# A decoder step with PEER: a quarter of one tile's value columns gathered by index, peer_v loaded in halves, sample dots spread over three engines

## The chip, the core and the metric

The kernel runs on 1 core of one Trainium2 chip. The metric is the device time of one execution in microseconds (us). The kernel before took 2538.61 us, the median of 3 runs (2535.29 to 2541.30).

## The reference, cut to what matters

One layer of a hybrid decoder: RMSNorm, an input projection into an mLSTM and an S5 group, an output projection, then a PEER feed-forward, then a gated projection. It is done for 256 prompt tokens and 32 sample tokens (8 requests of 4) with the same float32 weights. The change is in the PEER part:

```python
# T tokens, 8 heads, top 16 of 128*128 = 16384 experts each; U, V: (16384, 2048)
idx = e1 * PEER_KEYS + e2                 # (T, 8, 16): 128 experts a token
g = jax.nn.softmax(vs, axis=-1)
ub = jnp.take(U, ib, axis=0)
act = jax.nn.gelu(jnp.einsum('thkd,td->thk', ub, xb)) * gb
vb = jnp.take(V, ib, axis=0)
return jnp.einsum('thk,thkd->td', act, vb)
```

So every token has 128 pairs (expert, weight), and its output is the sum of 128 weighted rows of V, each 2048 columns wide.

## The kernel before, in words

Everything up to PEER (projections, mLSTM, S5) is left alone but for names of semaphores. In PEER the tokens lie in three tiles: prompt tokens 0 to 127, prompt tokens 128 to 255, and the 32 sample tokens, whose 128 pairs are spread over 128 partitions as 4 head groups by 32 tokens, with 32 pairs in each partition.

First every prompt token's U rows are gathered by indirect DMAs from GpSimd's queue (`gather`, L1082), one row per partition at a time, and VectorE makes the dots (L1337). Then the weights of the two prompt tiles are spread by one-hot matmuls (L1175) into `dense`, [128 keys, 128 blocks, 256 tokens].

**The value stage** (called so below) is the loop over PK = 128 blocks b. A block is 128 rows of peer_v, 2048 columns, 1 MB, loaded whole by SyncE's queue into `natural[b % 2]` (`sp_peer`, L1073). For exactness the product is made of three float32r products: high parts of V and of the weights, and their remainders.

- ScalarE (`act_peer`, L1304 to L1320) makes `vh`, the high part of V, in two column halves (hf = 0, 1; L1318), and the high part of the weights of the next block (L1307). The copy of a half waits until TensorE is done with the same half of the block before (`v_done`).
- VectorE (`dve_peer`, L1459 to L1471) makes `act_l` (L1460) at the head of the block and the two halves of `vl` (L1464). `vl_done` is also what lets SyncE's queue load block b + 2 over block b.
- TensorE (`tile`, L1191 to L1207) does for each half, for both prompt tiles i and both 512-column banks c: weight high and weight low by `vh` (L1200, 8 matmuls), then weight high by `vl` (L1205, 4 matmuls). That is 24 matmuls of 512 columns a block. Prompt tile 1 accumulates in banks 4 to 7, tile 0 in 0 to 3.

**The sample tokens** go beside that loop: `sample_dot(j)` for j = 0 to 31 on VectorE (L1446, a fused multiply and sum over 2048 columns) in every second block, b = 1, 3, ..., 63; the gelu on ScalarE at b = 70; `gated(2)` on VectorE at b = 72; `sample_add(j)` on VectorE (L1454, L1456) in blocks 74 to 105. Their rows, 128 of 8 KB a time, come through two buffers `srow[0]` and `srow[1]` by indirect DMAs (L1117) that GpSimd's queue issues, each when the use of the buffer before it is over.

What sets the order: each engine's instructions are in the order of the program, written out by hand, and each queue waits in order. `o.settle()` makes VectorE wait for its own earlier results before it goes on.

After the loop the sums are copied from PSUM (`otok`, L1474 for tile 1), turned, and added to the residual; then comes the tail (the gated projection and the final norm).

Of the kernel before, what the change touches and what calls it, by code (L numbers as in the profile page):

```python
# [107 lines left out]
def build(nc, ins, outs):  # L108
    ctx = ExitStack()
    with ctx:  # L110
# [341 lines left out]
        def dve_s5_setup(v, o):  # L452
# [4 lines left out]
            v.wait_ge(sem("dt_ready"), 1)  # L457
# [16 lines left out]
            o.do(v.tensor_scalar(th, th, 3.1415925, -3.1415925, ALU.min, ALU.max), sem("theta_ready"))  # L474
# [12 lines left out]
            v.wait_ge(sem("trig_ready"), 1)  # L487
# [22 lines left out]
            o.do(v.tensor_tensor(fim, fim, t, ALU.mult), sem("abf_rows"))  # L510

            v.wait_ge(sem("gate_done"), 1)
            v.wait_ge(sem("vec_in"), 16 * 9)
            o.do(v.tensor_scalar(rows8, ps[5][0:8, 0:T], gb8[:, 0:1], None, ALU.add), sem("gate_copied"))
            v.wait_ge(sem("abf_done"), 1)
            o.do(v.tensor_copy(abT, ps[4][:, 0:4 * NJ].rearrange("p (a b) -> p a b", a=4)), sem("abf_copied"))
# [45 lines left out]
        def dve_s5_scan(v, o):  # L562
            o.settle()
            v.wait_ge(sem("s0_copied"), 1)
# [494 lines left out]
        otok = wk(19700, 2, D)  # L1059
        COLS = [slice(0, P), slice(P, 2 * P), slice(2 * P, NI)]  # L1060

        def sp_peer(sp):

            sp.wait_ge(sem("q_used"), 4 * KD)
            sp.dma_start(keyn, ins["peer_keys"][0].rearrange("h c k d -> k (h c) d")).then_inc(sem("key_in"), 16)

            for s in range(2):
                sp.wait_ge(sem("dot_done"), NG - NG % NR + s - (NR if NG % NR <= s else 0) + 1)
                sp.dma_start(natural[s], v_v[:, s, :]).then_inc(sem(f"v_in{s}"), 16)
            with sp.Fori(1, PK // 2) as i:  # L1070
                for s in range(2):
                    sp.wait_ge(sem("vl_done"), i * 4 + (2 * s - 2))
                    sp.dma_start(natural[s], v_v[:, ds(i * 2 + s, 1), :].rearrange("a b d -> a (b d)")).then_inc(  # L1073
                        sem(f"v_in{s}"), 16)

        def pool_peer(pool):
# [34 lines left out]
            for half, (table, done) in enumerate(((u_rows, "s_dot"), (v_rows, "s_added"))):  # L1111
                for j in range(NS_):
                    if j >= 2:
                        pool.wait_ge(sem(done), j - 1)
                    elif half:
                        pool.wait_ge(sem("s_dot"), NS_ - 1 + j)
                    pool.indirect_dma_start(srow[j % 2], None, table,  # L1117
                                            bass.IndirectOffsetOnAxis(ap=idx[:, NG + j:NG + j + 1], axis=0)).then_inc(
                        sem(f"s_in{j % 2}"), 16)

        def pe_peer(pe):
# [69 lines left out]
            def tile(b, slot, first, last):  # L1191
                for hf in range(2):
# [10 lines left out]
                    for i in range(2):  # L1203
                        for c in range(2):
# [12 lines left out]
            pe.wait_ge(sem("s_added"), NS_)  # L1217
# [11 lines left out]
        def act_peer(act, o):  # L1229
# [30 lines left out]
            def softmax_exp(i, groups):  # L1260
                act.wait_ge(sem("idx_ready"), groups)
                o.do(act.activation(gt[:, COLS[i]], gt[:, COLS[i]], ACT.Exp), sem("vexp_ready"))

            def values(i):
                act.wait_ge(sem("dot_done"), P * (i + 1))
                o.do(act.activation(val[:, COLS[i]], val[:, COLS[i]], ACT.Gelu_apprx_tanh), sem("gelu_done"))  # L1266
# [43 lines left out]
            for b in range(PK):  # L1310
                if b == 70:
                    act.wait_ge(sem("s_dot"), NS_)
                    o.do(act.activation(val[:, COLS[2]], val[:, COLS[2]], ACT.Gelu_apprx_tanh), sem("gelu_done"))
# [11 lines left out]
        def dve_peer(v, o):  # L1325
# [60 lines left out]
            def softmax(i):  # L1386
# [4 lines left out]
                v.wait_ge(sem("vexp_ready"), i + 1)  # L1391
# [6 lines left out]
            def gated(i):  # L1398
                v.wait_ge(sem("gelu_done"), i + 1)
# [30 lines left out]
            dots(NG)  # L1430
            gated(1)
# [12 lines left out]
            def sample_dot(j):  # L1444
                v.wait_ge(sem(f"s_in{j % 2}"), 16 * (j // 2 + 1))
                o.do(v.tensor_tensor_reduce(srow[j % 2], srow[j % 2], cS, 1.0, 0.0, ALU.mult, ALU.add,  # L1446
                                            val[:, NG + j:NG + j + 1]), sem("s_dot"))

            def sample_add(j):
# [3 lines left out]
                if j == 0:  # L1453
                    o.do(v.tensor_scalar(acc, srow[0], a, None, ALU.mult), sem("s_added"))  # L1454
                else:
                    o.do(v.scalar_tensor_tensor(acc, srow[j % 2], a, acc, ALU.mult, ALU.add), sem("s_added"))  # L1456

            for b in range(PK):
                v.wait_ge(sem("ah_done"), b + 1)  # L1459
                o.do(v.tensor_tensor(act_l[:, b % 2, :], dense[:, b, :], act_h[:, b % 2, :].bitcast(F32), ALU.subtract),  # L1460
                     sem("al_done"))
# [10 lines left out]
            v.wait_ge(sem("v_done"), 2 * PK)  # L1472
            for c in range(4):
                o.do(v.tensor_copy(otok[:, 1, 512 * c:512 * c + 512], ps[4 + c]), sem("o_copied1"))  # L1474
# [132 lines left out]
        def _(sp):  # L1607
            for i, (t0, n) in enumerate(TOK):
                src = ins["x_prompt"][0, t0:t0 + n, :] if i < 2 else ins["x_sample"].rearrange("b s d -> (b s) d")
                sp.dma_start(xin[0:n, i, :], src).then_inc(sem(f"x_in{i}"), 16)  # L1610
# [90 lines left out]
        def _(pe):  # L1701
            pe.wait_ge(sem("const_ready"), 1)

            for g in range(12):
                i, q = divmod(g, 4)
                n = TOK[i][1]
                if q == 0:
                    pe.wait_ge(sem(f"x_in{i}"), 16)
# [17 lines left out]
            m.then_inc(sem("gate_done"), 1)  # L1726
# [244 lines left out]
```

## Time and profile before

| what | value |
|---|---|
| runs | 2535.29, 2538.61, 2541.30 us |
| the profiled execution's own time | 2536.39 us |
| its span in the profile | 2534.7 us |
| granted TensorE clock, mean of the span | 0.81 |
| busy: TensorE, VectorE, ScalarE, GpSimd | 69%, 72%, 26%, 19% |
| value stage, first to last matmul | 1627.5 to 2360.2 us |

Read it so: the profile is one execution; its rows add up against 2536.39 us, which is 2.2 us less than the median. Busy shares over the whole span mix stages with different limits, so the value stage is read by itself. PEclk is the granted clock as a share of full speed: 1.00 is the higher of its two levels (2.4 GHz), 0.50 the lower (1.2 GHz).

### The profile page before, as it was taken

Reading aid. Unit: us, or ns where it says so; the run is one execution under the profiler, and the core shown is the slowest. Engines: PE = TensorE matmul, PEld = TensorE weight load, DVE = VectorE, ACT = ScalarE, POOL = GpSimd, SP = SyncE. Lnnn points to the kernel's source line nnn. Section 1 sums busy time; section 2 is a strip of 40 time slices with the busy share of each in tenths; the row PEclk is TensorE's granted clock in tenths of the full one; section 3 lists DMA queues with packets and bytes.
Section 4 is the critical chain, followed back from the end, with each engine's and each line's share of the span. In section 5 each row is a group of like instructions: output and inputs, shape, how many; then the busy total and the mean of one; then the engine's idle time right before and its main releaser. Section 6 shows DMA issues by size and latency. Waiting matters only on the chain.

```text
span 2534.7 us, 24643 instructions
## 1 busy us (share of the span) xinstructions
PE 1745.6 (69%) x8393; PEld 1427.3 (56%) x8393; DVE 1815.2 (72%) x2687; ACT 667.1 (26%) x1100; POOL 479.2 (19%) x530
## 2 busy tenths in 40 slices
PE   7899999898979000000002332799999999999897
PEld 6677777767978000000002332677877877778697
DVE  3268783466665999999998887676766678864566
ACT  2210003211334000000003441344444443444443
POOL 0000000000000223333327995610100011100000
PEclk9879999887988555555555555999999999999898
DMA  6314442443543889999989996277777689965353
GB/s 160 100 34 132 133 133 83 122 133 117 165 116 113 298 309 372 367 417 422 352 325 332 371 376 280 98 270 278 280 278 286 232 291 334 356 229 194 108 150 104
DMA packets 228628, 585.92 MB, mean 231 GB/s; under 512 B 24340, under 2 KB 170388, under 8 KB 170388
## 3 DMA queue, kind: packets, MB, share of 16 engines
q0 software_dynamic: 46080, 335.56, 35.0%
q1 hardware_dynamic: 182484, 249.61, 30.3%
q8 instruction: 27, 0.44, 0.1%
q14 instruction: 37, 0.30, 0.0%
HBM read 573.01 MB, written 12.13 MB: 231 GB/s over the span
## 4 chain that ended last, share of the span: by engine, by line
PE 30%; DMA 7%; DVE 6%; POOL 5%; issue 1%; ACT 1%; SPq 0%; DVEq 0%; POOLq 0%; ACTq 0%
PE ps L1200 16%; PE ps L1205 8%; POOL work L1091 4%; DMA ring<-in_peer_v 3%; DMA ring<-in_peer_u,work 3%; DVE ring L1337 2%; PE ps L385 1%; PE ps L386 1%; PE ps L387 1%; DMA low<-in_peer_u,work 1%; POOL ring L1082 1%; ACT v_high L1318 1%; DVE low L1337 1%; PE ps L1527 1%; DVE v_low L1464 0%
## 5 line engine op out<-in xcount | busy, mean ns | idle before, releaser
L1337 DVE CUSTOM_DVE_ANT_0 ring<-ring,ps 128x2048 f32<-128x2048 f32 x205 | 466.8, 2280 | 41.9 <-DMA ring<-in_peer_u,work 40.3
L1464 DVE TENSOR_TENSOR v_low<-ring,v_high 128x1024 fp32r<-128x1024 f32 x256 | 314.8, 1230 | 224.3 <-ACT v_high L1318 223.4
L1082 POOL DMA_INDIRECT ring<-in_peer_u,work x205 | 197.7, 964 | 1125.2 <-DVE work L1383 809.1
L1318 ACT CAST v_high<-ring 128x1024 fp32r<-128x1024 f32 x256 | 268.2, 1047 | 261.4 <-DMA ring<-in_peer_v 131.9
L1200 PE MATMUL ps<-v_high,act_h 128*128 128x512 f32 x1024 | 325.2, 399 | 10.5 <-ACT v_high L1318 10.1
L1200 PE MATMUL ps<-v_high,act_l 128*128 128x512 f32 x1024 | 322.8, 396 | 0.0
L262 PE MATMUL ps<-low,ring 128*128 128x288 f32 x1280 | 315.9, 411 | 6.5 <-DVE low L304 6.5
L1183 PE MATMUL ps<-ident,work 128*128 128x128 f32 x6 | 1.8, 439 | 460.5 <-DVE work L1401 460.5
L262 PEld LDWEIGHTS ps<-low,ring 128*128 128x128 f32 x1280 | 246.2, 193 | 76.5 <-issue 7.7
L1205 PE MATMUL ps<-v_low,act_h 128*128 128x512 f32 x1024 | 280.4, 395 | 0.0
L1175 PE MATMUL ps<-work 128*128 128x128 f32 x512 | 106.4, 373 | 233.6 <-POOL work L1091 233.6
L1183 PEld LDWEIGHTS ps<-ident,work 128*128 128x128 f32 x6 | 1.0, 212 | 461.0 <-DVE work L1401 461.0
L1175 PEld LDWEIGHTS ps<-work 128*128 128x128 f32 x512 | 91.1, 268 | 249.3 <-POOL work L1091 249.3
L1200 PEld LDWEIGHTS ps<-v_high,act_h 128*128 128x128 f32 x1024 | 190.1, 189 | 65.8 <-DVE act_l L1460 14.4
L1205 PEld LDWEIGHTS ps<-v_low,act_h 128*128 128x128 f32 x1024 | 193.6, 189 | 45.8
L1200 PEld LDWEIGHTS ps<-v_high,act_l 128*128 128x128 f32 x1024 | 193.6, 189 | 45.8
L441 DVE TENSOR_TENSOR part_l<-ring,part_h 128x512 fp32r<-128x512 f32 x160 | 108.3, 690 | 94.4 <-ACT part_h L425 94.2
L1091 POOL TENSOR_SCALAR work<-iota,ex 128x128 f32<-128x128 f32 x192 | 157.6, 831 | 15.6 <-ACT rs L1270 13.2
L425 ACT CAST part_h<-ring 128x512 fp32r<-128x512 f32 x160 | 98.5, 621 | 144.0 <-PE ps L387 141.0
L1337 DVE CUSTOM_DVE_ANT_0 low<-low,ps 128x2048 f32<-128x2048 f32 x51 | 116.3, 2280 | 7.4 <-DMA low<-in_peer_u,work 7.0
L1307 ACT CAST act_h<-work 128x256 fp32r<-128x256 f32 x128 | 52.0, 406 | 160.9 <-PE ps L1205 160.3
L1266 ACT ACTIVATE work<-work 128x128 f32<-128x128 f32 x2 | 0.6, 310 | 303.2 <-DVE work L1337 303.2
(365 smaller groups left out, 2869.1 us busy)
## 6 DMA issues: line engine op xcount, KB each, us to landing
ring<-in_peer_v SPq DMA_DIRECT2D x128, 1024.0 KB, 5.5
ring<-in_w_in SPq DMA_DIRECT2D x20, 2048.0 KB, 8.3
ring<-in_w_out SPq DMA_DIRECT2D x16, 1024.0 KB, 5.9
ring<-in_w_ple_gate SPq DMA_DIRECT2D x16, 1024.0 KB, 5.8
out<-work SPq DMA_DIRECT2D x37, 256.0 KB, 3.0
work<-in_state_mlstm_C SPq DMA_DIRECT2D x32, 256.0 KB, 4.9
ring<-in_peer_w_q SPq DMA_DIRECT2D x8, 1024.0 KB, 5.5
ring<-in_w_glu SPq DMA_DIRECT2D x4, 1024.0 KB, 5.0
```

The source lines that it names most:

```text
L262: m = pe.matmul(ps[2 * s + c][:, 0:T], ring[:, s, k * WB + c * P:k * WB + (c + 1) * P], rhs[:, k, :], start=(k == 0), stop=(k == kt - 1))
L425: o.do(act.copy(part_h[:, q, :], natural[s][:, 512 * k:512 * k + 512]), sem("high_done"))
L441: o.do(v.tensor_tensor(part_l[:, q, :], src, part_h[:, q, :].bitcast(F32), ALU.subtract), sem("low_done"))
L1082: pool.indirect_dma_start(rows[n % NR], None, u_rows, bass.IndirectOffsetOnAxis(ap=idx[:, n:n + 1], axis=0)).then_inc(sem(f"g_in{n % NR}") ...
L1091: m = pool.tensor_scalar(ohA[s][:, j, :], iota[:], ex3[:, 0, t + j:t + j + 1], ex3[:, 2, t + j:t + j + 1], ALU.is_equal, ALU.mult)
L1175: m = pe.matmul(ps[2 + s][:, j * P:(j + 1) * P], ohA[s][:, j, :], ohB[s][:, j, :], start=True, stop=True)
L1200: pe.matmul(ps[4 * i + 2 * hf + c], a, vh[:, hf, 512 * c:512 * c + 512], start=first and a is a_h, stop=False)
L1205: m = pe.matmul(ps[4 * i + 2 * hf + c], act_h[:, slot, i * P:(i + 1) * P], vl[:, hf, 512 * c:512 * c + 512], start=False, stop=last)
L1307: o.do(act.copy(act_h[:, b % 2, :], dense[:, b, :]), sem("ah_done"))
L1318: o.do(act.copy(vh[:, hf, :], natural[b % 2][:, 1024 * hf:1024 * hf + 1024]), sem("vh_done"))
L1337: o.do(v.tensor_tensor_reduce(rows[k % NR], rows[k % NR], cT[k // P], 1.0, 0.0, ALU.mult, ALU.add, val[:, k:k + 1]), sem("dot_done"))
L1464: o.do(v.tensor_tensor(vl[:, hf, :], natural[b % 2][:, 1024 * hf:1024 * hf + 1024], vh[:, hf, :].bitcast(F32), ALU.subtract), sem("vl_done"))
```

## The change

Four things at once.

1. **Quarter rows.** For prompt tile 1, columns 0 to 511 (bank 4) are no longer made by matmuls. TensorE leaves out 3 of the 24 matmuls of a block (half 0, tile 1, c = 0: weight high and low by `vh`, weight high by `vl`). In their place GpSimd's queue gathers in every block b the 512-column quarter rows of pair b of all 128 tokens (`late_rows`, 2 KB a partition, 256 KB), through three buffers, and VectorE adds them with their weight into `vacc` (`late_add(b)`, one scalar_tensor_tensor over 128x512). The indices of tile 1 are shifted left by 2 once, since a row is now a quarter.
2. **Halves.** A block of peer_v is loaded as two DMAs of 512 KB, each issued when `vl` of its own half is done.
3. **Sample dots.** They come 3 in 4 blocks (`dot_at`: blocks 2, 3, 4, 6, 7, 8, 10, ... 43). Odd j stay on VectorE. Even j (blocks 2, 4, 7, 10, 12, 15, ... 42): GpSimd multiplies the 2048 columns in place (`sample_product`), ScalarE sums them with a copy that accumulates, one block later. The gelu goes to block 46, `gated(2)` to 47, the adds to blocks 48 to 125, two in five blocks.
4. **Order.** `act_l` of block b + 1 is made at the end of block b, ahead of `late_add(b)`; the high part of the weights of block b + 1 comes after both halves of `vh`. GpSimd's queue has a loop over the blocks: late rows of block b + 3 (which wait for `late_add(b)`), then sample rows, then a product.

Several semaphores elsewhere are merged into shared ones with other counts (`zoh_pe`, `zoh_dve`, `zoh_act`, `act_gates`, `nat_row_in`, `s_used`); no work moves there.

```diff
         def sp_peer(sp):
...
+            def half_in(b, s, h):
+                sp.dma_start(natural[s][:, 1024 * h:1024 * h + 1024], b[..., 1024 * h:1024 * h + 1024]).then_inc(
+                    sem(f"nat_row_in{s}" if h == 0 else f"nat_half_in{s}"), 16)
...
             with sp.Fori(1, PK // 2) as i:
                 for s in range(2):
-                    sp.wait_ge(sem("vl_done"), i * 4 + (2 * s - 2))
-                    sp.dma_start(natural[s], v_v[:, ds(i * 2 + s, 1), :].rearrange("a b d -> a (b d)")).then_inc(
-                        sem(f"v_in{s}"), 16)
+                    for h in range(2):
+                        sp.wait_ge(sem("vl_done"), i * 4 + (2 * s + h - 3))
+                        half_in(v_v[:, ds(i * 2 + s, 1), :].rearrange("a b d -> a (b d)"), s, h)
...
+        dot_at = {2 + 4 * j // 3: j for j in range(TS)}
+        add_at = {48 + 5 * j // 2: j for j in range(TS)}
+        GELU_AT = 46
...
         def pool_peer(pool):
...
+            def late_rows(k):
+                if k >= 3:
+                    pool.wait_ge(sem("vb_used"), k - 2)
+                pool.indirect_dma_start(vb[k % 3], None, v_rows.rearrange("e (c d) -> (e c) d", d=DG),
+                                        bass.IndirectOffsetOnAxis(ap=idx[:, P + k:P + k + 1], axis=0)).then_inc(
+                    sem(f"vb_in{k % 3}"), 16)
+            def sample_rows(j, table):
+                if table is v_rows:
+                    if j == 0:
+                        pool.wait_ge(sem("s_summed"), NS_ // 2)
+                    else:
+                        pool.wait_ge(sem("s_used"), NS_ // 2 + j - 1)
+                elif j >= 2:
+                    pool.wait_ge(sem("s_used" if j % 2 else "s_summed"), j // 2)
+                pool.indirect_dma_start(srow[j % 2], None, table,
+                                        bass.IndirectOffsetOnAxis(ap=idx[:, NG + j:NG + j + 1], axis=0)).then_inc(
+                    sem(f"s_in{j % 2}"), 16)
+            def sample_product(j):
+                pool.wait_ge(sem("s_in0"), 16 * (j // 2 + 1))
+                pool.tensor_tensor(srow[0], srow[0], cS, ALU.mult).then_inc(sem("s_product"), 1)
+            pool.wait_ge(sem("idx_ready"), 10)
+            for j in range(2):
+                sample_rows(j, u_rows)
+            for k in range(3):
+                late_rows(k)
+            for b in range(PK):
+                if b + 3 < P:
+                    late_rows(b + 3)
+                for at, last in ((b - 1, 1), (b - 2, 0)):
+                    if at in dot_at and dot_at[at] % 2 == last:
+                        j = dot_at[at] + 2
+                        sample_rows(j % NS_, u_rows if j < NS_ else v_rows)
+                if b in dot_at and dot_at[b] % 2 == 0:
+                    sample_product(dot_at[b])
+                if b - 1 in add_at and add_at[b - 1] + 2 < NS_:
+                    sample_rows(add_at[b - 1] + 2, v_rows)
...
         def pe_peer(pe):
...
-                            for c in range(2):
+                            for c in range(i * (1 - hf), 2):
                                 pe.matmul(ps[4 * i + 2 * hf + c], a, vh[:, hf, 512 * c:512 * c + 512],
...
                     for i in range(2):
-                        for c in range(2):
+                        for c in range(i * (1 - hf), 2):
                             m = pe.matmul(ps[4 * i + 2 * hf + c], act_h[:, slot, i * P:(i + 1) * P],
...
         def act_peer(act, o):
...
             for b in range(PK):
...
-                act.wait_ge(sem(f"v_in{b % 2}"), 16 * (b // 2 + 1))
                 for hf in range(2):
+                    if hf == 0:
+                        act.wait_ge(sem(f"nat_row_in{b % 2}"), 16 * (b // 2 + 2))
+                    else:
+                        act.wait_ge(sem(f"nat_half_in{b % 2}"), 16 * (b // 2 + 1))
                     if b >= 1:
                         act.wait_ge(sem("v_done"), 2 * b + hf - 1)
                     o.do(act.copy(vh[:, hf, :], natural[b % 2][:, 1024 * hf:1024 * hf + 1024]), sem("vh_done"))
-                    if hf == 0 and b + 1 < PK:
-                        gates_high(b + 1)
+                if b + 1 < PK:
+                    gates_high(b + 1)
+                if b - 1 in dot_at and dot_at[b - 1] % 2 == 0:
+                    j = dot_at[b - 1]
+                    act.wait_ge(sem("s_product"), j // 2 + 1)
+                    o.do(act.activation(srow[0], srow[0], ACT.Copy, accum_out=val[:, NG + j:NG + j + 1]), sem("s_summed"))
...
         def dve_peer(v, o):
...
+            def late_add(k):
+                v.wait_ge(sem(f"vb_in{k % 3}"), 16 * (k // 3 + 1))
+                a = val[:, P + k:P + k + 1]
+                o.settle()
+                if k == 0:
+                    o.do(v.tensor_scalar(vacc, vb[0], a, None, ALU.mult), sem("vb_used"))
+                else:
+                    o.do(v.scalar_tensor_tensor(vacc, vb[k % 3], a, vacc, ALU.mult, ALU.add), sem("vb_used"))
...
+            gates_low(0)
             for b in range(PK):
...
                 for hf in range(2):
...
-                if b % 2 == 1 and b // 2 < NS_:
-                    sample_dot(b // 2)
-                if b == 72:
+                if b + 1 < PK:
+                    gates_low(b + 1)
+                late_add(b)
+                if b in dot_at and dot_at[b] % 2 == 1:
+                    sample_dot(dot_at[b])
+                if b == GELU_AT + 1:
                     gated(2)
-                if 74 <= b < 74 + NS_:
-                    sample_add(b - 74)
+                if b in add_at:
+                    sample_add(add_at[b])
             v.wait_ge(sem("v_done"), 2 * PK)
+            o.settle()
             for c in range(4):
-                o.do(v.tensor_copy(otok[:, 1, 512 * c:512 * c + 512], ps[4 + c]), sem("o_copied1"))
+                o.do(v.tensor_copy(otok[:, 1, 512 * c:512 * c + 512], vacc if c == 0 else ps[4 + c]), sem("o_copied1"))
```

## Rows read from the trace of the kernel before

**Rows 1.** Busy time by stretch: sample dots, then gelu and sample adds, then neither.

```profile
core 0: us, PE busy (x) PEld busy (x) DVE busy (x) ACT busy (x) POOL busy (x), PEclk, DMA share, GB/s
1627.50:1974.00 346.50, 344.95 (x1467) 276.06 (x1468) 236.54 (x244) 146.94 (x185) 33.72 (x31) 1.00 0.78 279
1974.00:2240.00 266.00, 259.24 (x1090) 204.13 (x1089) 204.11 (x173) 108.94 (x137) 37.63 (x32) 0.99 0.84 307
2240.00:2360.20 120.20, 120.18 (x518) 97.09 (x516) 58.66 (x64) 50.18 (x62) 0.00 (x0) 1.00 0.52 175
```

**Rows 2.** The chain that ended last: start us, us, what.

```profile
1671.73 1.87 PE ps L1200 x8
1673.60 0.94 PE ps L1205 x4
1674.53 1.86 PE ps L1200 x8
```

**Rows 3.** Groups of instructions by line, whole span: count, busy us, mean ns, idle before.

```profile
L1318 ACT CAST v_high<-ring 128x1024 fp32r<-128x1024 f32 x256 | 268.2, 1047 | 261.4 <-DMA ring<-in_peer_v 131.9 <-PE ps L1205 129.5
L1456 DVE SCALAR_TENSOR_TENSOR low<-work,low 128x2048 f32<-128x2048 f32 x16 | 37.6, 2351 | 4.0 <-DMA work<-in_peer_v,work 2.1
L990 DVE SCALAR_TENSOR_TENSOR work<-work,ps 128x512 f32<-128x512 f32 x32 | 23.6, 746 | 26.4 <-PE ps L809 26.2
L1255 ACT CAST fs_h<-ffn_h 128x2048 fp32r<-128x2048 f32 x1 | 1.9, 1902 | 0.0
```

**Rows 4.** Instructions in order of time around one sample dot; start us, us.

```profile
1703.00 0.41 ACT L1307 CAST act_h<-work 128x256 fp32r<-128x256 f32 x1 [1.70 <-PE ps L1205]
1703.31 1.04 ACT L1318 CAST v_high<-ring 128x1024 fp32r<-128x1024 f32 x1
1704.39 1.22 DVE L1464 TENSOR_TENSOR v_low<-ring,v_high 128x1024 fp32r<-128x1024 f32 x1 [1.83 <-ACT v_high L1318]
1705.53 2.29 DVE L1446 CUSTOM_DVE_ANT_0 low<-low 128x2048 f32<-128x2048 f32 x1
...
1707.74 0.08 DVE L1446 DVE_READ_ACCUMULATOR2_ANT work<- 128x1 f32 x1
1707.74 0.42 DVE L1460 TENSOR_TENSOR act_l<-work,act_h 128x256 fp32r<-128x256 f32 x1
1708.09 0.94 POOL L1117 DMA_INDIRECT low<-in_peer_u,work  x1 [10.21 <-DVE work L1446]
1708.13 1.23 DVE L1464 TENSOR_TENSOR v_low<-ring,v_high 128x1024 fp32r<-128x1024 f32 x1
```

**Rows 5.** GpSimd's queue, two gathers back to back at the stage's start.

```profile
1625.87 1.03 POOL L1117 DMA_INDIRECT low<-in_peer_u,work  x1 [1.76 <-PE ps L1175]
1627.21 0.94 POOL L1117 DMA_INDIRECT work<-in_peer_u,work  x1 [0.30 <-issue]
```

**Rows 6.** DMA issues of the stage: count, KB each, median us from issue to landing.

```profile
ring<-in_peer_v SPq DMA_DIRECT2D x126, 1024.0 KB, 5.5
work<-in_peer_u,work POOLq DMA_INDIRECT x16, 6.0
low<-in_peer_v,work POOLq DMA_INDIRECT x16, 7.8
```

**Rows 7.** One source line, L1117: all 64 sample gathers, from issue to landing.

```profile
DMA to landing us min/median/max: 5.4/6.3/10.3
```

**Rows 8.** GpSimd's computing instructions, by form; mean ns after the busy time.

```profile
L1091 POOL TENSOR_SCALAR work<-iota,ex 128x128 f32<-128x128 f32 x192 | 157.6, 831 | 15.6 <-ACT rs L1270 13.2 <-PE ps L1175 1.2
L1671 POOL TENSOR_SCALAR_AFFINE_SELECT ident<-ident 128x128 f32<-128x128 f32 x1 | 0.3, 291 | 0.2 <-POOL ex L1669 0.2
L1688 POOL TENSOR_SCALAR_AFFINE_SELECT ex<-ex 128x4 f32<-128x4 f32 x1 | 0.2, 180 | 0.0
```

**Rows 9.** Busy time by stretch, where transfers run closest to full.

```profile
2070.00:2080.00 10.00, 9.80 (x42) 7.63 (x41) 9.20 (x8) 3.42 (x4) 1.58 (x3) 1.00 0.98 366
2110.00:2120.00 10.00, 7.41 (x32) 5.67 (x31) 6.61 (x7) 3.95 (x6) 1.88 (x2) 0.99 0.96 365
2120.00:2130.00 10.00, 10.00 (x38) 7.99 (x37) 7.30 (x7) 3.24 (x5) 0.94 (x1) 0.84 0.89 320
```

**Rows 10.** TensorE in order of time across one stall of 2.6 us.

```profile
2119.34 0.91 PE L1200 MATMUL ps<-v_high,act_h 128*128 128x512 f32 x2 [2.59 <-ACT v_high L1318]
2122.61 1.34 PE L1205 MATMUL ps<-v_low,act_h 128*128 128x512 f32 x4
2123.79 0.63 PE L1200 MATMUL ps<-v_high,act_h 128*128 128x512 f32 x2
```

More of the change, by code:

```diff
@@ L509, in dve_s5_setup @@
             o.do(v.tensor_tensor(fre, fre, t, ALU.mult))
[L510 to L512 removed]
+            o.do(v.tensor_tensor(fim, fim, t, ALU.mult), sem("zoh_dve"))
+            v.wait_ge(sem("zoh_pe"), 1)
             v.wait_ge(sem("vec_in"), 16 * 9)
[L514 to L516 removed]
+            o.do(v.tensor_scalar(rows8, ps[5][0:8, 0:T], gb8[:, 0:1], None, ALU.add), sem("zoh_dve"))
+            v.wait_ge(sem("zoh_pe"), 2)
+            o.do(v.tensor_copy(abT, ps[4][:, 0:4 * NJ].rearrange("p (a b) -> p a b", a=4)), sem("zoh_dve"))
             o.settle()
@@ L563, in dve_s5_scan @@
             o.settle()
-            v.wait_ge(sem("s0_copied"), 1)
+            v.wait_ge(sem("zoh_act"), 4)
             ts = [t[:, :, :, 0] for t in tS]
@@ L1059, in build @@
         otok = wk(19700, 2, D)
+        DG = 512
+        vb = [low[:, KD * T + 2 * D:KD * T + 2 * D + 512], wk(O_OH + 2048, 1, 512)[:, 0, :]]
+        vacc = wk(X + NI, 1, 512)[:, 0, :]
+        vb.append(alias("late_row", sb_at["rstd"], DG, dt=F32))
+        dot_at = {2 + 4 * j // 3: j for j in range(TS)}
+        add_at = {48 + 5 * j // 2: j for j in range(TS)}
+        GELU_AT = 46
         COLS = [slice(0, P), slice(P, 2 * P), slice(2 * P, NI)]
@@ L1110, in pool_peer @@
             pool.wait_ge(sem("idx_ready"), 9)
[L1111 to L1119, printed above, removed]
+            def late_rows(k):
[4 more added lines that the diff above has]
+                    sem(f"vb_in{k % 3}"), 16)
@@ L1430, in dve_peer @@
             dots(NG)
+            o.do(v.tensor_scalar(idx[:, COLS[1]], idx[:, COLS[1]], 2, None, ALU.logical_shift_left), sem("idx_ready"))
             gated(1)
@@ L1453, in sample_add, with gates_low @@
                 if j == 0:
-                    o.do(v.tensor_scalar(acc, srow[0], a, None, ALU.mult), sem("s_added"))
+                    o.do(v.tensor_scalar(acc, srow[0], a, None, ALU.mult), sem("s_used"))
                 else:
-                    o.do(v.scalar_tensor_tensor(acc, srow[j % 2], a, acc, ALU.mult, ALU.add), sem("s_added"))
+                    o.do(v.scalar_tensor_tensor(acc, srow[j % 2], a, acc, ALU.mult, ALU.add), sem("s_used"))
+            def late_add(k):
[6 more added lines that the diff above has]
+                    o.do(v.scalar_tensor_tensor(vacc, vb[k % 3], a, vacc, ALU.mult, ALU.add), sem("vb_used"))
+            def gates_low(b):
+                v.wait_ge(sem("ah_done"), b + 1)
+                o.do(v.tensor_tensor(act_l[:, b % 2, :], dense[:, b, :],
+                                     act_h[:, b % 2, :].bitcast(F32), ALU.subtract), sem("al_done"))
+            gates_low(0)
             for b in range(PK):
-                v.wait_ge(sem("ah_done"), b + 1)
-                o.do(v.tensor_tensor(act_l[:, b % 2, :], dense[:, b, :], act_h[:, b % 2, :].bitcast(F32), ALU.subtract),
-                     sem("al_done"))
                 for hf in range(2):
@@ L1813, in _ @@
             act.wait_ge(sem("vec_done"), 1)
-            o.do(act.copy(gv[:], ps[4][:, 0:88]), sem("vec_copied"))
+            o.do(act.copy(gv[:], ps[4][:, 0:88]), sem("zoh_act"))
             act.wait_ge(sem("xt_copied1"), 6)
```

57 lines of the change are left out of this document (29 added, 28 removed).

## The prediction

> **What bounds the kernel now.** I first read the busy time by stretch [rows 1]. Through the whole value stage (1627.5 to 2360.2 us, 732.7 us) TensorE is busy 97% or more, VectorE 68% to 77% beside sample work, transfers 52% to 84% of their share. Then the chain that ended last [rows 2]: it runs through the matmuls, 8 and 4 at a time, and a group of 12 comes every 2.80 us, so a matmul costs 0.2333 us and a block of 24 costs 5.60. 128 blocks are 716.8 us; the stage loses only 15.9 us to anything else. So TensorE bounds this stage, with little to spare elsewhere. Each removed matmul is worth 0.2333 us as long as no other chain takes more than the shorter block.
>
> **What goes.** 3 of 24 matmuls: a block becomes 21 x 0.2333 = 4.90 us. Over 128 blocks that is 89.6 us less. No other engine loses work: V is still split whole on ScalarE and VectorE, and all of it is still loaded.
>
> **What VectorE gets.** I count from the end of TensorE's half 1 of block b - 1. From rows 4: the high part is there after 1.09 us, `vl` at 2.28 (1.14 from start to start where another instruction follows), `act_l` at 2.75 with its hand-over. `late_add` is a scalar_tensor_tensor of 512 columns. The nearest row gives 0.75 (L990) [rows 3]; it reads PSUM, so I leave 0.1 either way. That makes 3.50. In a block without sample work VectorE then waits for ScalarE: hidden by TensorE. With a sample add (2.35 L1456, [rows 3], less its overlapping tail) it is at 5.82 and the next block's `vl` is ready at 7.05. TensorE wants it at 4.90 + 1.40 (6 matmuls by `vh`) = 6.30. So each of the 32 adds costs 0.75 us, **24 us**; bounds 0 (rows without such a stall, as now [rows 4]) and 1.0 a piece.
>
> **What the even dots do.** This decides. An even dot's row buffer `srow[0]` goes around: gather, product on GpSimd, sum on ScalarE, next gather. Every link is in some engine's fixed order.
> - ScalarE takes the sum after its work on block d + 1 (d the dot's block), and its next instruction is `vh` of block d + 2. While it waits for the product, TensorE gets no `vh`.
> - GpSimd's queue issues the next gather into that buffer only in its pass d + 2, after `late_add(d + 2)`. That add needs `vl` and hence `vh` of block d + 2, which stand behind the sum.
> - The next even dot is in block d + 3 or d + 2. With d + 2 the product waits for the very gather issued just before it.
>
> So from one sum's end to the next:
> - `vh`, two `vl`, `act_l`, `late_add`: 1.09 + 1.14 + 1.14 + 0.53 + 0.75 = 4.65 [rows 3, 4].
> - GpSimd's queue wakes 0.27 after VectorE's end (1707.82 to 1708.09) [rows 4]; the late row's issue is 0.94 + 0.30 = 1.24 [rows 5].
> - The gather lands 6.0 after its issue where one is in flight [rows 6]. In two of three turns an odd dot's gather of 1 MB is issued just ahead: 1.24 more, and 7.8, the median of the busier stretch. Bounds 5.4 and 10.3 [rows 7].
> - Product on GpSimd. No row shows two tensors of 2048 columns. Below: one input, from 4 to 128 columns 180 to 291 ns, 0.895 ns a column, gives 2.0 us. Above: the tensor_scalar with two per-partition operands, 831 ns for 128 columns, scaled whole, 13.3 us [rows 8]. I take the slope twice for two inputs, 0.18 + 2 x 1.83 = 3.8 us, since a plain multiply is nearest to the plain one-input rows. With the wake-up 4.1.
> - Hand-over and sum on ScalarE: 0.1 + 2.0 (a copy of 2048 columns is 1.90 L1255, [rows 3], and the read of an accumulator 0.08 on VectorE [rows 4]).
>
> That is 18.4 us with one gather and 21.4 with two. TensorE's own time for 3 or 2 blocks is 14.7 or 9.8. The chain is the longer in every turn. Per 8 blocks (3 even dots) 18.4 + 21.4 + 21.4 = 61.2 us, 7.65 a block, against 39.2 by TensorE and 44.8 now. The three odd dots on VectorE (2.21 each) fall into its waits and cost nothing; without that cover they would cost like the adds.
>
> The Trainium skill, page "GPSIMD Engine Reference", section 3.1, gives 4.5 us for this very operation and size; 16 products would then add 11 us. No run here shows it yet. Its page "SBUF — State Buffer" says that a VectorE instruction with two SBUF inputs and a GpSimd instruction that reads SBUF block each other whole. The product could so start up to one `vl` (1.23) late, 16 times, 20 us; that too speaks against the change.
>
> **The sum**, from 1627.5:
> - blocks 0 to 2: 14.7, and the first sum ends 6.0 later (late add 1.4 before the block's end, then 0.27 + 1.24 + 3.8 + 0.1 + 2.0): 20.7
> - 15 turns, 5 times 61.2: 306
> - `vh` and block 44: 6.0
> - blocks 45 to 127: 83 x 4.90 = 406.7
> - adds 24
> - slow restarts and transfers 5: after a stall of 2.6 us the clock was at its lower level (1.2 GHz) and 12 matmuls took 4.45 instead of 2.80 [rows 10]. In the dot blocks this hides in the wait for the next `vh`, since TensorE is idle there anyway.
>
> Sum 768.4, against 732.7: **+35.7 us**. Transfers: the dot blocks move 1.05 + 0.26 + 0.79 = 2.10 MB in 7.65 us, 275 GB/s, and the add blocks 1.73 MB in 5.2 us, 333 GB/s; at most 366 is seen [rows 9]. So transfers are full nowhere for long. Loading in halves gives each half about 8.8 us from free to needed, where a whole block has 7.4 now and takes 5.5 [rows 6]: ScalarE's 131.9 us of waiting for V [rows 3] shrinks, but TensorE lost little by it. Merged semaphores and the shift of the indices (one instruction of 128 columns) are nothing.
>
> The profiled execution took 2536.4, so 2572.1; the median lies 2.2 above it. I say 2574.
>
> **Rivals.**
> 1. *The chain is shorter than counted.* Product 2.0 (29 less) and gathers at 5.4 and 7.1 (10 less), adds partly hidden: -5 to -45 against the forecast, 2529 to 2569. For: both bounds stand in rows. Against: every hand-over I left out is longer, not shorter. Break-even is at 18.0 us a turn against 20.4 forecast. Chance 0.17, of which 0.10 ends faster.
> 2. *Transfers bound the dot blocks.* If the product were ready in time, 2.10 MB at 366 GB/s are 5.74 us a block, 230 us for the 40 blocks in place of 306: 76 less, 2498. It ends on the other side, from a chain below 15.3 us on. Against: the gather alone takes 6 us. Chance 0.06.
> 3. *TensorE and VectorE bound everything.* 627 + 48 sample instructions of 0.75 = 663: 70 faster than now, 2469, with transfers keeping up too. It needs a gather issued blocks ahead, which pass d + 2 excludes. Chance 0.05.
> 4. *The product is long, or the clock stays low.* At 6.5 us a product it is 43 more, 2617; at 13.3, 152 more. If TensorE ran all 40 dot blocks at 1.2 GHz, they would take 9.8 each, 392 instead of 306: 2660. For: 30% idle time in these blocks. Against: rows 10, where full speed was back within 4.5 us of work. Chance 0.12.
>
> That the change doesn't do what it says can be left out: the loops over c plainly drop 3 matmuls.
>
> **The numbers.** The forecast's case has 0.60, all of it slower. A measurement of this kernel can tell about 0.2%, 5 us, from no change. Faster 0.10 + 0.06 + 0.05 = 0.21; same 0.05, from case 1; slower the rest, 0.74. The range goes from 2527 (the low end of case 1, rounded out) to 2622 (a product of 6.5 us and a little more); it leaves out cases 2 and 3 and half of 4.
>
> **What would show it.** L1200 with 1792 matmuls and L1205 with 896. In blocks 2 to 44: TensorE about 65% busy, waiting for ScalarE's `vh`, ScalarE waiting for GpSimd's product, the product for a transfer; about 61 us for 8 blocks. In the later blocks 4.9 us each and about 0.75 more after an add. Wrong would be: dot blocks at 5 to 6 us each, ScalarE hardly waiting for GpSimd, or add blocks bound by transfers or late rows.

## The result, and the profile after

The changed kernel takes 2660.36 us (median of 4 runs, 2656.79 to 2661.62), the kernel before 2539.95 (4 runs beside it). The ratio is 1.0468, with a 95% interval of 1.0439 to 1.0498: slower by about 120 us. The forecast was slower by 35.7, in a range that ended at 2622.

The first view of the profile after is the busy time by stretch: the opening of the value stage, the dot blocks from the first product to the end of the last sum, and the rest of the stage. The columns are those of [rows 1].

```profile
1629.00:1652.00 23.00, 19.52 (x65) 15.22 (x66) 11.20 (x13) 7.07 (x10) 7.08 (x7) 0.78 0.76 273
1652.00:2031.30 379.30, 235.96 (x861) 182.11 (x859) 197.40 (x195) 126.37 (x155) 163.65 (x88) 0.80 0.64 226
2031.30:2484.00 452.70, 420.84 (x1764) 330.56 (x1764) 361.54 (x368) 201.76 (x252) 196.59 (x113) 1.00 0.88 312
```

The dot blocks are the stretch in which the sample dots are made. TensorE is 62% busy there and 93% in the rest. In [rows 1] it never fell below 97%. VectorE (52%), ScalarE (33%) and GpSimd (43%) are not full in the dot blocks either, and transfers stand at 0.64. No engine bounds them, so it is waits. The waits of that stretch, in us in total, times, and the longest:

```profile
DVE v_low L1532 <- ACT v_high L1369: 152.8, 42, 16.1
ACT low L1375 <- POOL low L1149: 149.8, 16, 15.3
...
PE ps L1247 <- ACT v_high L1369: 130.6, 15, 15.0
...
POOL low L1149 <- DMA low<-in_peer_u,work: 83.3, 15, 9.4
```

L1149 is the product on GpSimd, L1375 the sum on ScalarE, L1369 the copy to `vh`. Read from the bottom: GpSimd waits for the gather 15 times, ScalarE for the product 16 times, TensorE for `vh` 15 times. That is the predicted chain. One turn of it follows, without TensorE's rows. It is a turn from a dot in block d to one in block d + 2, in order of time:

```profile
1806.91 1.91 ACT L1375 ACTIVATE low<-low 128x2048 f32<-128x2048 f32 x1 [8.76 <-POOL low L1149]
...
1808.73 0.19 ACT L1375 ACTIVATION_READ_ACCUMULATOR low<-low 128x1 f32 x1
1808.82 1.98 ACT L1369 CAST v_high<-ring 128x1024 fp32r<-128x1024 f32 x2
1809.88 2.36 DVE L1532 TENSOR_TENSOR v_low<-ring,v_high 128x1024 fp32r<-128x1024 f32 x2 [7.35 <-ACT v_high L1369]
...
1812.71 0.75 DVE L1521 SCALAR_TENSOR_TENSOR work<-late_row,work 128x512 f32<-128x512 f32 x1
1813.73 0.95 POOL L1130 DMA_INDIRECT late_row<-in_peer_v,work  x1 [5.71 <-DVE work L1521]
...
1814.98 0.94 POOL L1143 DMA_INDIRECT work<-in_peer_u,work  x1 [0.30 <-issue]
...
1816.23 1.00 POOL L1143 DMA_INDIRECT low<-in_peer_u,work  x1 [0.30 <-issue]
...
1826.64 4.49 POOL L1149 TENSOR_TENSOR low<-low 128x2048 f32<-128x2048 f32 x1 [9.41 <-DMA low<-in_peer_u,work]
1831.17 1.91 ACT L1375 ACTIVATE low<-low 128x2048 f32<-128x2048 f32 x1 [12.91 <-POOL low L1149]
```

From the sum at 1806.91 to the next at 1831.17 are 24.3 us. From the late add's end (1813.46) GpSimd's queue wakes in 0.27 and issues the late row, the odd dot's gather and the even dot's gather. The last is issued at 1816.23, and the product that waits for it starts at 1826.64, 10.4 us later, where I had counted 7.8 and a wake-up of 0.3. What answers to [rows 6, 7, 8], the median us from issue to landing in the dot blocks and the group of the product:

```profile
ring<-in_peer_v SPq DMA_DIRECT2D x82, 512.0 KB, 6.1
work<-in_peer_u,work POOLq DMA_INDIRECT x15, 8.7
low<-in_peer_u,work POOLq DMA_INDIRECT x15, 10.3
...
L1149 POOL TENSOR_TENSOR low<-low 128x2048 f32<-128x2048 f32 x16 | 72.3, 4516 | 83.3 <-DMA low<-in_peer_u,work 83.3
```

The even dots' gathers take 10.3 us at the median (5.8 to 6.0 in the dot stretch before), and the product takes 4.52 where I had taken 3.8.

The granted clock is 0.80 in the dot blocks, and TensorE needs 236.0 us there for matmuls that take 200.9 at 0.2333 each (861 of them). That is no link of the turn: TensorE stands idle for the other 143 us, and in all 15 turns the last thing that the product waits for is its gather.

### The profile page after: what moved, and what is told of

Same layout as the page of the kernel before. It is cut to its first block, busy times and chain, and to the rows that moved or that the text cites. A ratio compares the mean times of both kernels' runs of the same rounds, so it can differ in the third digit from the quotient of the medians.

```text
span 2659.1 us, 25004 instructions
## 1 busy us (share of the span) xinstructions
PE 1700.6 (64%) x8009; PEld 1380.6 (52%) x8009; DVE 1886.3 (71%) x2784; ACT 696.1 (26%) x1132; POOL 773.3 (29%) x674
## 4 chain that ended last, share of the span: by engine, by line
PE 15%; DVE 14%; DMA 9%; POOL 9%; issue 3%; ACT 2%; DVEq 0%; ACTq 0%; POOLq 0%; SPq 0%
PE ps L1247 6%; DMA low<-in_peer_u,work 4%; POOL work L1105 4%; DVE v_low L1532 4%; PE ps L1252 4%; DVE low L1512 3%; DMA ring<-in_peer_u,work 2%; DVE ring L1392 2%; ACT v_high L1369 2%; POOL low L1149 2%; DMA work<-in_peer_u,work 2%; DVE work L1521 1%; PE ps L385 1%; PE ps L387 1%; PE ps L386 1%
## 5 line engine op out<-in xcount | busy, mean ns | idle before, releaser
L1247 PE MATMUL ps<-v_high,act_h 128*128 128x512 f32 x896 | 309.6, 416 | 143.9 <-ACT v_high L1369 143.8
L1369 ACT CAST v_high<-ring 128x1024 fp32r<-128x1024 f32 x256 | 266.9, 1049 | 366.5 <-PE ps L1252 317.8
L1247 PE MATMUL ps<-v_high,act_l 128*128 128x512 f32 x896 | 305.8, 412 | 0.0
L1252 PE MATMUL ps<-v_low,act_h 128*128 128x512 f32 x896 | 263.4, 411 | 37.0 <-DVE v_low L1532 37.0
L1247 PEld LDWEIGHTS ps<-v_high,act_h 128*128 128x128 f32 x896 | 176.9, 200 | 192.6 <-issue 151.1
L1252 PEld LDWEIGHTS ps<-v_low,act_h 128*128 128x128 f32 x896 | 172.6, 196 | 93.7 <-DVE v_low L1532 55.0
L1247 PEld LDWEIGHTS ps<-v_high,act_l 128*128 128x128 f32 x896 | 178.5, 199 | 43.1
L441 DVE TENSOR_TENSOR part_l<-ring,part_h 128x512 fp32r<-128x512 f32 x160 | 108.3, 690 | 94.4 <-ACT part_h L425 94.3
L1105 POOL TENSOR_SCALAR work<-iota,ex 128x128 f32<-128x128 f32 x192 | 157.2, 828 | 15.6 <-ACT rs L1317 13.2
L1392 DVE CUSTOM_DVE_ANT_0 low<-low,ps 128x2048 f32<-128x2048 f32 x51 | 116.3, 2281 | 10.4 <-DMA low<-in_peer_u,work 9.9
L1130 POOL DMA_INDIRECT low<-in_peer_v,work x43 | 81.1, 1887 | 132.4 <-DVE work L1521 125.5
L1130 POOL DMA_INDIRECT late_row<-in_peer_v,work x42 | 76.0, 1808 | 126.7 <-DVE work L1521 125.8
```

Source lines behind the costliest of these rows:

```text
L441: o.do(v.tensor_tensor(part_l[:, q, :], src, part_h[:, q, :].bitcast(F32), ALU.subtract), sem("low_done"))
L1105: m = pool.tensor_scalar(ohA[s][:, j, :], iota[:], ex3[:, 0, t + j:t + j + 1], ex3[:, 2, t + j:t + j + 1], ALU.is_equal, ALU.mult)
L1130: pool.indirect_dma_start(vb[k % 3], None, v_rows.rearrange("e (c d) -> (e c) d", d=DG), bass.IndirectOffsetOnAxis(ap=idx[:, P + k:P + k + ...
L1247: pe.matmul(ps[4 * i + 2 * hf + c], a, vh[:, hf, 512 * c:512 * c + 512], start=first and a is a_h, stop=False)
L1252: m = pe.matmul(ps[4 * i + 2 * hf + c], act_h[:, slot, i * P:(i + 1) * P], vl[:, hf, 512 * c:512 * c + 512], start=False, stop=last)
L1392: o.do(v.tensor_tensor_reduce(rows[k % NR], rows[k % NR], cT[k // P], 1.0, 0.0, ALU.mult, ALU.add, val[:, k:k + 1]), sem("dot_done"))
```

## The experiments

Each ratio is to the kernel before, run beside it on the same chip; the kernel before had medians of 2535.8 to 2538.3 us there. Where a single run is said, the time is of one execution.

Two kernels of the first group take the dot sharing apart, two test links of the chain.

**All dots on VectorE, same blocks.**

```diff
-                if b in dot_at and dot_at[b] % 2 == 1:
+                if b in dot_at:
                     sample_dot(dot_at[b])
...
-                for at, last in ((b - 1, 1), (b - 2, 0)):
...
-                    sample_product(dot_at[b])
+                if b - 1 in dot_at:
+                    j = dot_at[b - 1] + 2
+                    sample_rows(j % NS_, u_rows if j < NS_ else v_rows)
```

> All 32 sample dots on VectorE in the same blocks, no product on GpSimd and no sum on ScalarE; the rest as in the changed kernel. Theory (the chain gather, product, sum, next block's vh sets the dot blocks): the chain is gone, the dot blocks fall from 8.9-9 us to what transfers allow, 2.10 MB at 366 GB/s = 5.7 us, the rest stays at 5.4: the stage about 705 us instead of 855, the kernel about 2510, faster than both. Rival (the late rows and their transfers slow the dot blocks whoever does the dots): the gathers stay in the same blocks, so the dot blocks stay near 8 us or more and the kernel above 2600.

Measured: 2605.80 us, 1.0275 of before (1.0245 to 1.0305). That is 55 us better than the changed kernel and 96 worse than expected. The rival's numbers hold: above 2600, and from the first to the last even dot 317.6 us pass (1651.1 to 1968.7), 7.9 a block. Its reason, the late rows and their transfers, is not shown: the version without any late row, below, has 8.1 a block. VectorE in order of time, in the dot blocks:

```profile
1757.57 0.75 DVE L1511 SCALAR_TENSOR_TENSOR work<-work 128x512 f32<-128x512 f32 x1
1765.90 2.29 DVE L1492 CUSTOM_DVE_ANT_0 work<-work,low 128x2048 f32<-128x2048 f32 x1 [7.58 <-DMA work<-in_peer_u,work]
```

The dot itself now waits 7.6 us for its row, and that happens 10 times (75.5 us). With 3 dots in 4 blocks over two buffers, a gather is issued one or two blocks ahead and takes 9.2 us at the median. So the wait belongs to the density of the dots and the length of the gather, whoever makes the dots.

**A product of 512 columns.** One line: `tensor_tensor` over `[:, 0:512]`.

> The GpSimd product is made for 512 of the 2048 columns, so three quarters of every even sample dot are left out of the product; gathers and sums keep their size. Theory: the product (4.5 us) is a link of the chain in each of 15 turns; at about 1.2 us each turn falls by 3.3 us, the kernel by 50 us to about 2610. Rival (transfers set the turns): the gathers are the same, the time moves by less than 15 us.

Measured: 2622.20 us in a single run, 38 less than the changed kernel (about 50 were expected). The product takes 1.26 to 1.36 us in most turns. From first to last product 337.0 us pass (1651.34 to 1988.34) instead of 372.1: 2.3 us a turn for a product shorter by 3.2. So the product is a link of the chain. What takes the other 0.9 us a turn back was not separated; the gathers still take 9.9 us at the median.

**The next even gather one pass earlier.**

```diff
-                for at, last in ((b - 1, 1), (b - 2, 0)):
+                for at, last in ((b - 1, 1), (b - 1, 0)):
```

> The gather for the next even dot is issued one pass of the GpSimd queue earlier (right behind the sum on ScalarE, and no longer behind late_add of block d+2 and its late row). Theory: that takes the links vh, two vl, act_l, late_add, wake-up and one issue, some 6 us, out of each of 15 turns: about 2570, if the shorter turns do not run into TensorE's own 14.7 us. Rival (transfers set the turns): the same bytes, less than 20 us change.

Measured: 2609.13 us in a single run, 51 less. The turns take 320.3 us in all (1652.27 to 1972.54), 3.5 less each, where 6 were expected. GpSimd now waits only 25.9 us for gathers instead of 83.3. The even gather, issued alone behind the sum, lands in 6.4 us at the median instead of 10.3. Another wait shows. GpSimd and VectorE in order of time:

```profile
1823.30 4.87 POOL L1149 TENSOR_TENSOR low<-low 128x2048 f32<-128x2048 f32 x1
1823.66 4.79 DVE L1525 TENSOR_TENSOR act_l<-work,act_h 128x256 fp32r<-128x256 f32 x1
```

`act_l` takes 4.79 us instead of 0.42: it does not end before the product does.

**The changed kernel without quarter rows** (24 matmuls, no late rows, no late add).

```diff
-                            for c in range(i * (1 - hf), 2):
+                            for c in range(2):
...
-                    late_rows(b + 3)
...
-                late_add(b)
```

> The changed kernel without the quarter rows: 24 matmuls a block again, no late rows, no late add; shared dots and halves stay. Theory: without late_rows the queue on GpSimd is not held to late_add(d+2), the gather follows the sum at once, a turn needs about 14 us against 11 to 17 of TensorE's: near the kernel before, 2540 to 2570. Rival (the product and VectorE block each other in SBUF, quarter rows or not): the dot blocks stay slow, above 2600.

Measured: 2607.93 us in a single run, where 2540 to 2570 was expected; the rival's time stands. Dense and shared dots together cost about 70 us without any quarter row. The rival's reason is only a part of it: GpSimd waits 94.1 us for gathers here too, and the even ones take 10.3 us at the median with no late row beside them. A VectorE instruction that starts while the product runs ends late, as here:

```profile
1769.20 4.59 POOL L1149 TENSOR_TENSOR low<-low 128x2048 f32<-128x2048 f32 x1 [8.87 <-DMA low<-in_peer_u,work]
...
1769.50 5.38 DVE L1528 TENSOR_TENSOR v_low<-ring,v_high 128x1024 fp32r<-128x1024 f32 x1 [1.58 <-ACT v_high L1365]
```

This `vl` takes 5.38 us instead of 1.22.

The second group spreads the dots: one in every second block, so that four blocks lie between two uses of a buffer.

**Spread, all dots on VectorE.**

```diff
-        dot_at = {2 + 4 * j // 3: j for j in range(TS)}
-        add_at = {48 + 5 * j // 2: j for j in range(TS)}
-        GELU_AT = 46
+        dot_at = {2 + 2 * j: j for j in range(TS)}
+        add_at = {70 + 7 * j // 4: j for j in range(TS)}
+        GELU_AT = 67
```

> Sample dots all on VectorE and only every second block (2 to 64), gelu at 67, adds from block 70, 4 in 7; quarter rows and halves as in the changed kernel. Theory (3 dots in 4 blocks over two row buffers make whoever needs the dot wait for a gather that was issued only one or two blocks ago): four blocks now lie between two uses of a buffer, nobody waits for a gather, a block costs 4.9 us and each of the 64 sample instructions 1.0 to 1.2 us of late vl: stage about 697 us, kernel about 2500, 35 us faster than before the change. Rival (late rows and their issues slow every block): no better than 5.7 us a block, 2540 or more.

Measured: 2537.61 us, ratio 1.0003 (0.9985 to 1.0021): no difference from before. Against the dense dots on VectorE it is 68 us better. No dot waits for a row any more, though the gathers still take 9.0 us. But the 35 us that were expected against the kernel before are not there. The total idle time for late `vl` is this:

```profile
PE ps L1246 <- DVE v_low L1522: 71.1, 64, 3.9
```

64 times, once for every sample instruction, TensorE waits for VectorE. It is 0.74 to 0.75 us in nearly all of the dot blocks, as the forecast's rule has it. The adds of this version sometimes stand in two blocks in a row (4 in 7), and there it is more. But 64 to 77 us of this wait were in the expectation (1.0 to 1.2 each), so it is not what is missing. The stage takes 724.1 us (1631.6 to 2355.7), of which 653.0 are TensorE at work and 71.1 this wait; the expectation had 627 for the work (128 blocks of 4.9). The granted clock was 0.98; how much of these 26 us is the clock was not separated.

**Spread, even dots shared.** The even dots go to GpSimd and ScalarE as in the changed kernel, the sum one block later still.

> The same spread schedule, but even dots shared as in the changed kernel (product on GpSimd, sum on ScalarE, the sum two blocks later). Theory: no gather is waited for, but VectorE, whose instructions read two tensors in SBUF, stands still for most of each 4.5 us product: 16 times about 2 us more than the dot on VectorE would cost, kernel 2510 to 2540, slower than with all dots on VectorE. Rival (only the waits for gathers mattered, the product itself is free): equal to or faster than with all dots on VectorE, since VectorE has 16 dots less.

Measured: 2595.34 us, ratio 1.0231 (1.0198 to 1.0263), 58 more than with all dots on VectorE. The direction was expected, the size was not (2510 to 2540). GpSimd hardly waits for gathers here (8.9 us in all). GpSimd, VectorE and TensorE in order of time:

```profile
1754.59 4.57 POOL L1149 TENSOR_TENSOR low<-low 128x2048 f32<-128x2048 f32 x1 [0.97 <-DMA low<-in_peer_u,work]
1755.26 4.98 DVE L1532 TENSOR_TENSOR v_low<-ring,v_high 128x1024 fp32r<-128x1024 f32 x1 [2.46 <-ACT v_high L1369]
...
1760.30 0.96 PE L1252 MATMUL ps<-v_low,act_h 128*128 128x512 f32 x3 [2.88 <-DVE v_low L1532]
```

`vl` is held for 3.8 us and TensorE idle for 2.9. The stage of the profiled execution is 63.5 us longer than in the version above (787.6 against 724.1). Of these, 33.4 are longer waits for late `vl` (104.5 against 71.1), 6.6 are waits for late `vh`, and 23.4 are longer work of TensorE (676.4 against 653.0), at a granted clock of 0.95 instead of 0.98. ScalarE's waits for V (94.3 us against 49.0) may have a share that I did not separate. The page "SBUF — State Buffer" of the Trainium skill, section "Who interferes with whom", says that a VectorE instruction with two SBUF inputs and a GpSimd instruction that reads SBUF exclude each other for the whole instruction. The traces agree: 4.8 to 5.4 us for instructions of 0.42 and 1.22.

**Halves alone, on the kernel before.**

> The kernel before with only the loads of peer_v in halves. Theory: TensorE loses 15.9 us of the stage to other work, most of it waits for a V block during the sample adds; halves give each load more time: 3 to 12 us faster. Rival (twice as many transfers and waits on SyncE's queue cost as much as they bring): within 3 us.

Measured: 2536.73 us, ratio 0.9998 (0.9984 to 1.0013). ScalarE's waits for V fall from 131.9 [rows 3] to 53.8 us, and the time does not move: the rival stands. But the halves change how long a gather takes. The issues of the dot stretch (1627 to 1974), count, KB each and median us to landing:

```profile
ring<-in_peer_v SPq DMA_DIRECT2D x124, 512.0 KB, 5.8
low<-in_peer_u,work POOLq DMA_INDIRECT x15, 8.9
work<-in_peer_u,work POOLq DMA_INDIRECT x15, 8.9
```

Whole loads took 5.4 us in this stretch, and the same gathers beside them 5.8 and 6.0. The gathers, their order and their spacing (one every 11.2 us) are the same, so the halves alone add about 3 us to each landing. Here nothing waits for a gather, and it costs nothing. Why a gather takes longer beside halves is open.

**Spread, all dots on VectorE, whole loads.**

> As the spread schedule with all dots on VectorE, but peer_v loaded whole again. Theory: with blocks of 4.9 us a whole block has only about 6 us from free to needed, and 1 MB took 5.5 to 6.8 us before: waits for V in most blocks with sample rows beside them, 20 to 50 us slower than with halves. Rival: less than 10 us.

Measured: 2550.55 us, ratio 1.0051 (1.0033 to 1.0068), 13 more than with halves. ScalarE waits 300.9 us for V, 103 times, instead of 49.0. With the shorter block, halves are worth 13 us, less than the 20 expected. With the old block they are worth nothing. What they do in the changed kernel, where every turn waits for a gather, was not run.

The third group moves one VectorE instruction. Right after the first half of `vl` VectorE waited for the second half of `vh`; the late add is put there.

**Late add between the halves of `vl`**, on the spread schedule with all dots on VectorE.

```diff
                                          vh[:, hf, :].bitcast(F32), ALU.subtract), sem("vl_done"))
+                    if hf == 0:
+                        late_add(b)
...
-                late_add(b)
...
+        add_at = {68 + 15 * j // 8: j for j in range(TS)}
+        GELU_AT = 65
```

> The spread schedule with all dots on VectorE (dots in every second block from 2, adds from block 68, 8 in 15), and late_add moved to between the two halves of vl, where VectorE waited for ScalarE's second half. Theory (what is left in the spread schedule is vl of the next block coming late behind late_add and a sample instruction): vl is ready in time after every sample instruction, the stage falls from 727 us to 650 to 690, now near what transfers need (235 MB at 350 GB/s are 671 us); the kernel 2465 to 2500. Rival (transfers already bound the spread schedule): less than 10 us better, 2528 to 2540.

Measured: 2491.59 us, ratio 0.9822 (0.9808 to 0.9836), within what was expected. This version beats both kernels: 46 us less than before, 169 less than the changed kernel. From the first to the last matmul by `vl` the stage takes 683.7 us (1630.3 to 2314.0) against 723.7 in the version above. The adds lie a little farther apart here too (8 in 15 blocks), so the 46 us are of both moves together. The stage by busy time, and the largest waits:

```profile
1629.00:2314.90 685.90, 649.66 (x2686) 500.56 (x2684) 581.40 (x610) 305.84 (x383) 269.06 (x190) 0.99 0.93 339
...
ACT v_high L1363 <- DMA ring<-in_peer_v: 197.6, 110, 3.8
...
PE ps L1246 <- DVE v_low L1522: 28.5, 49, 5.6
```

TensorE's waits for late `vl` are down from 71.1 to 28.5 us. Transfers are at 0.93 and 339 GB/s, and ScalarE waits for V 110 times.

**The same without 125 of the 128 late gathers.**

> The same, but only the first 3 of 128 late rows are gathered; VectorE adds them again and again, so columns 0 to 511 of prompt tile 1 are left out of what is computed, and 33 MB of transfers and 125 issues are gone. If transfers bound the version with late_add in the middle, this one is 20 to 40 us faster and near TensorE's own 627 us for the stage (2435 to 2450). If VectorE or the order of instructions bounds it, the time moves by less than 10 us.

Measured: 2502.15 us, not faster but 11 us slower in one run. The share of the transfers falls to 0.83, ScalarE still waits 158.3 us for V, and a half of V takes 6.7 us. So the bytes of the late rows do not set the time of the version above. Why it got slower stays open.

**Late add between the halves, on the changed kernel itself.**

> The changed kernel (dense shared dots) with late_add between the halves of vl and nothing else changed. Theory: in the dot blocks one vl and act_l (1.6 us) leave the chain gather, product, sum, vh, late_add, gather: 15 turns, 20 to 25 us; in the add blocks 32 times 0.75 us: 24 us less; together 2610 to 2620. Rival (transfers bound both parts): less than 15 us better, above 2645.

Measured: 2624.33 us in a single run, 36 less than the changed kernel; 40 to 50 were expected. From first to last product 363.3 us pass (1649.39 to 2012.71) instead of 372.1: 9 of the 20 to 25 counted for the turns. 3 more are won ahead of the first product. From the last product to the last matmul it is 435.6 us (2012.7 to 2448.3) instead of 459.6: 24.0 less, where 24 were counted for the 32 adds. TensorE's waits for late `vl` in the blocks after the last sum fall from 30.6 to 2.2 us.

## Why the prediction was wrong in size

The direction and the place were right; the 124 us between the two profiled executions divide as follows.

- **What goes** (89.6 us): right. The block has 21 matmuls, at the same 0.233 us each while the granted clock is 1.00, and blocks without any wait are there.
- **The adds** (24 us): right in size. From the last product on, the stage takes 459.6 us (2024.7 to 2484.3) against 447.6 counted. Moving the late add away gave 24.0 us of it back, and the spread version shows the 0.75 us wait. Of the 12.0 us above the count, 6.6 are late `vl` (30.6 for 24); the rest was not separated.
- **The turns** (306 us): this is the step that failed. 15 turns took 372.1 us. By kind: 22.8 with one gather (three blocks), 24.7 and 26.9 with two, against 18.4, 21.4 and 21.4. For three turns that is 13.2 us too little. By links, each the mean of its kind:
  - The **landing of the gather** was mis-sized most. From its issue to the product's start 8.4, 10.4 and 11.0 us pass; I had counted 6.3, 8.1 and 8.1 with the wake-up. That is 7.2 of the 13.2. In the turns with one gather only 0.7 to 2.3 us of it are waiting: before the product GpSimd's queue still issues a late row, which waits for its late add, and the odd dot's gather, and I had left this path out. In the other turns the product waits 4.9 to 9.5 us. I took 6.0 from a stretch with one sample gather in flight and whole loads beside it, and 7.8 from the adds. My account of the difference is a burst: two sample gathers, a late row and a block of V are asked for within a few us, 1.05 + 1.05 + 0.26 + 1.05 = 3.4 MB, which at 366 GB/s [rows 9] would be 9.3 us, an estimate. The runs bear it out only in part. Issued alone, the even gather lands in 6.4; without late rows it still takes 10.3; and halves alone bring a single gather from 6.0 to 8.9. I had counted the halves as a gain only. A rival is thus left open: that much of the longer landing comes from the halves. The changed kernel with whole loads would tell, and it was not run.
  - The **product and the sum**: 6.5 us where 5.9 were counted, 2.0 of the 13.2, nearly all of it the product (4.5 against 3.8). The page "GPSIMD Engine Reference" of the Trainium skill, section 3.1, has 4497 ns for a tensor_tensor of this size (an add there, a multiply here), and the trace agrees: 4.49 at the median. Scaling a one-input instruction twice was the poorer guide.
  - **From the sum's end to the gather's issue**: 7.9, 7.8 and 9.4 us where 6.2, 7.4 and 7.4 were counted, 4.1 of the 13.2. Index gathers on GpSimd's queue took 1.4 to 2.8 us instead of 0.94 when VectorE was at work. In the turns of 26.9 an odd dot also waited for its own row, 1.9 to 6.6 us, which I had called free.
- **The opening**: the first product started 23.6 us into the stage instead of 14.8 (8.8 us). VectorE waited 7.2 us for the first late row behind two sample gathers, and TensorE stood idle for 3.5 us of it. The granted clock was 0.78 there, and TensorE's 65 matmuls took 19.5 us instead of 15.2. I had counted blocks 0 to 2 at full speed.
- Sum: 1.5 ahead of the stage + 8.8 + 66.1 + 12.0 = 88.4 us more than the 35.7 forecast.

Of the rivals, number 4 named a long product as the way to a larger loss; it was the landing that was long. Its other case, all dot blocks at the lower clock, gives 2660, just what was measured, and that is chance: TensorE was idle for 143 us of the dot blocks, and the clock was 0.80 there and not 0.50. Number 3, TensorE and VectorE as the only bounds, was dismissed with the right reason: with the dots spread that reason is gone, and the version with the late add in the middle has a stage of 684 us where number 3 said 663. What I did not see is that the chain does not need GpSimd: with all dots on VectorE in the same blocks the kernel is still 2.75% slower than before. The cause is two row buffers at 3 dots in 4 blocks, with gathers that take 9 us. Spreading the dots takes 68 us away. Sharing them costs in both schedules where it was tested by itself: 55 us in the dense one (2660 against 2606) and 58 in the spread one.

So the four parts are worth, as far as the runs separate them: quarter rows pay only in the best version (46 us, together with halves, spread dots and the late add between the halves) and nothing before the late add was moved; halves pay 13 us beside quarter rows and spread dots, nothing alone, and are untested in the changed kernel; shared dots lose 55 to 58; dense dots lose 68.

## What to carry to other kernels

Before moving work to another engine, follow its buffer around: gather, use, release, next gather. If the issue of the next gather stands in a queue behind work that itself waits for the use, the loop's length is the time, and busy shares say nothing of it. A transfer's landing belongs to its surroundings: the same gather of 1 MB took 6.0 us beside whole loads, 8.9 beside halves and 10.3 beside halves in a burst, while the mean rate of the stretch was only 226 GB/s. When the change resizes or reorders the loads beside it, the old landing is no measurement of the new one. Put a small added instruction where its engine waits today, not where the program reads best: in the changed kernel the late add cost about 0.75 us whenever a sample add followed, and the move between the two halves gave these 24 us back.

## What the runs showed of the hardware that I had not expected

- A GpSimd product of 128x2048 in SBUF holds VectorE instructions with two SBUF inputs until it is over (0.42 us became 4.79, 1.22 became 4.98 and 5.38), while the product itself took 4.5 to 4.9 us in these rows.
- Halving the loads of peer_v (1 MB to 512 KB), with nothing else changed, took the landing of gathers of 1 MB from 5.8 and 6.0 us to 8.9.
- VectorE holds up the issue of index gathers on GpSimd's queue. VectorE at 2299.48 and GpSimd's queue at 2299.65 in the changed kernel, in order of time:

```profile
2299.48 2.35 DVE L1512 SCALAR_TENSOR_TENSOR low<-low,work 128x2048 f32<-128x2048 f32 x1
2299.65 3.01 POOL L1130 DMA_INDIRECT low<-in_peer_v,work  x1 [3.21 <-DVE work L1521]
```

The issue takes 3.01 us instead of 0.94: it ends 0.83 us after the VectorE instruction does. Over the 128 late gathers the median is 1.69 us, against 0.94 for the sample gathers before. No run here isolates what in the issue waits.
